# Output projection of a two-layer hybrid backbone: the left half accumulated feature block by feature block over all token tiles

## What was changed

In layer and stage order:

- The splits of feature blocks 0 and 1 (activation and left weight half) move ahead of the last gating step: on ScalarE before the last sigmoid, on VectorE before the last multiplication.
- `finish_cols(1)` moves from the end of the gating stage to behind the split of left block 3, and ScalarE awaits it before the weights of left block 4 instead of before all of them. The small reduction into `each_of_four` moves behind all splits.
- On TensorE all groups of the product (eight banks in layer 0, four in layer 1) are opened first. The left half then runs block by block, with all token tiles inside a block. The right half runs tile by tile as before. The left bank of a tile is announced as full by the first matmul of that tile's right half, so the order of announcements stays.

The number of matmuls, splits and bytes is unchanged.

```diff
--- before.py
+++ after.py
@@ -1185,11 +1185,25 @@
                             nc.scalar.activation(br_hi[:, c, 0:n_tok], (oT, bT, fT)[b][:, c, 0:n_tok], ACT.Copy)\
                                 .then_inc(br_hi_ready[l], 1)
 
+                def split_out(j, k):
+
+                    wait_out_weights(act_e, l, j, k)
+                    if j == 0:
+                        act_e.wait_ge(merged[l], KC + k + 1)
+                        nc.scalar.activation(h_hi_of[l][:, k, 0:n_tok], mT_of[l][:, k, 0:n_tok], ACT.Copy).then_inc(h_hi_ready[l], 1)
+                    if l == 0 and (j, k) == (0, 4):
+                        act_e.wait_ge(cols_ready, 2)
+                    w, high, _ = out_weights(l, j, k)
+                    nc.scalar.activation(high, w, ACT.Copy).then_inc(w_hi_ready[l], 1)
+
                 split_branch(0)
                 for b in range(3):
                     for dc in range(KC):
                         n = b * KC + dc
                         wait_full(act_e, l, "g", b, dc)
+                        if n == 3 * KC - 1:
+                            split_out(0, 0)
+                            split_out(0, 1)
                         if n >= 2:
                             wait_emptied(act_e, l, "y", (n - 2) // KC, (n - 2) % KC)
                         nc.scalar.activation(tmp2[:, n % 2, 0:n_tok], bank(l, "g", b, dc)[:, 0:n_tok], ACT.Sigmoid,
@@ -1206,16 +1220,10 @@
 
 
 
-                if l == 0:
-                    act_e.wait_ge(cols_ready, 2)
                 for j in range(2):
                     for k in range(KC):
-                        wait_out_weights(act_e, l, j, k)
-                        if j == 0:
-                            act_e.wait_ge(merged[l], KC + k + 1)
-                            nc.scalar.activation(h_hi_of[l][:, k, 0:n_tok], mT_of[l][:, k, 0:n_tok], ACT.Copy).then_inc(h_hi_ready[l], 1)
-                        w, high, _ = out_weights(l, j, k)
-                        nc.scalar.activation(high, w, ACT.Copy).then_inc(w_hi_ready[l], 1)
+                        if (j, k) > (0, 1):
+                            split_out(j, k)
                 wait_emptied(act_e, l, "y", 2, KC - 1)
                 for t in range(act):
                     if t >= 2:
@@ -1635,20 +1643,31 @@
                         ins.then_inc(psum_full, 1)
                         sum_chunks("y", b, dc)
 
+                def out_step(t, j, k):
+
+                    dst = bank(l, "out", t, j)
+                    _, high, low = out_weights(l, j, k)
+                    hi, lo = h_hi_of[l][:, k, tile(t)], m_lo_of[l][:, k, tile(t)]
+                    first = nc.tensor.matmul(dst, hi, high, start=k == 0, stop=False)
+                    nc.tensor.matmul(dst, hi, low, start=False, stop=False)
+                    return first, nc.tensor.matmul(dst, lo, high, start=False, stop=k == KC - 1)
+
                 for t in range(act):
                     for j in range(2):
-                        dst = group(l, "out", t, j)
-                        for k in range(KC):
-                            if t == 0:
-                                if j == 0:
-                                    pe.wait_ge(h_lo_ready[l], KC + k + 1)
-                                pe.wait_ge(w_lo_ready[l], len(IN_TILES) + 3 * KC + KC * j + k + 1)
-                            _, high, low = out_weights(l, j, k)
-                            hi, lo = h_hi_of[l][:, k, tile(t)], m_lo_of[l][:, k, tile(t)]
-                            nc.tensor.matmul(dst, hi, high, start=k == 0, stop=False)
-                            nc.tensor.matmul(dst, hi, low, start=False, stop=False)
-                            ins = nc.tensor.matmul(dst, lo, high, start=False, stop=k == KC - 1)
-                        ins.then_inc(psum_full, 1)
+                        group(l, "out", t, j)
+                for k in range(KC):
+                    pe.wait_ge(h_lo_ready[l], KC + k + 1)
+                    pe.wait_ge(w_lo_ready[l], len(IN_TILES) + 3 * KC + k + 1)
+                    for t in range(act):
+                        out_step(t, 0, k)
+                for t in range(act):
+                    for k in range(KC):
+                        if t == 0:
+                            pe.wait_ge(w_lo_ready[l], len(IN_TILES) + 3 * KC + KC + k + 1)
+                        first, ins = out_step(t, 1, k)
+                        if k == 0:
+                            first.then_inc(psum_full, 1)
+                    ins.then_inc(psum_full, 1)
                 transpose_late(2, act)
 
                 dst = group(l, "rt")
@@ -2213,11 +2232,25 @@
                             V.tensor_tensor((oT_lo, bT_lo, fT_lo)[b][:, c, 0:n_tok], (oT, bT, fT)[b][:, c, 0:n_tok],
                                             br_hi[:, c, 0:n_tok].bitcast(f32), ALU.subtract).then_inc(br_lo_ready[l], 1)
 
+                def split_out(j, k):
+
+                    wait_out_weights(dve, l, j, k)
+                    if j == 0:
+                        dve.wait_ge(h_hi_ready[l], KC + k + 1)
+                        V.tensor_tensor(m_lo_of[l][:, k, 0:n_tok], mT_of[l][:, k, 0:n_tok], h_hi_of[l][:, k, 0:n_tok].bitcast(f32), ALU.subtract)\
+                            .then_inc(h_lo_ready[l], 1)
+                    w, high, low = out_weights(l, j, k)
+                    dve.wait_ge(w_hi_ready[l], len(IN_TILES) + 3 * KC + KC * j + k + 1)
+                    V.tensor_tensor(low, w, high.bitcast(f32), ALU.subtract).then_inc(w_lo_ready[l], 1)
+
                 split_branch(0)
 
                 for b in range(3):
                     for dc in range(KC):
                         n = b * KC + dc
+                        if n == 3 * KC - 1:
+                            split_out(0, 0)
+                            split_out(0, 1)
                         wait_full(dve, l, "y", b, dc)
                         wait_emptied(dve, l, "g", b, dc)
                         if b == 0:
@@ -2235,20 +2268,16 @@
                         if l == 0:
                             for c, half in chunks_at(n):
                                 add_piece(1, c, half)
-                            if n in (2, 23):
-                                finish_cols(n // 12)
-                V.tensor_reduce(each_of_four, ident.rearrange("p (g e) -> p e g", e=NE), AX, ALU.add)
+                            if n == 2:
+                                finish_cols(0)
 
                 for j in range(2):
                     for k in range(KC):
-                        wait_out_weights(dve, l, j, k)
-                        if j == 0:
-                            dve.wait_ge(h_hi_ready[l], KC + k + 1)
-                            V.tensor_tensor(m_lo_of[l][:, k, 0:n_tok], mT_of[l][:, k, 0:n_tok], h_hi_of[l][:, k, 0:n_tok].bitcast(f32), ALU.subtract)\
-                                .then_inc(h_lo_ready[l], 1)
-                        w, high, low = out_weights(l, j, k)
-                        dve.wait_ge(w_hi_ready[l], len(IN_TILES) + 3 * KC + KC * j + k + 1)
-                        V.tensor_tensor(low, w, high.bitcast(f32), ALU.subtract).then_inc(w_lo_ready[l], 1)
+                        if (j, k) > (0, 1):
+                            split_out(j, k)
+                        if l == 0 and (j, k) == (0, 3):
+                            finish_cols(1)
+                V.tensor_reduce(each_of_four, ident.rearrange("p (g e) -> p e g", e=NE), AX, ALU.add)
 
                 dve.wait_ge(grow_loaded, 64 + 32 * l)
                 for t in range(act):
```

## The computation

```python
y_attn = attention(q, k_read, v_read) @ prm["w_mla_out"]
y_conv = short_conv(...) @ prm["w_conv_out"]
y_four = fourier_mix(...) @ prm["w_four_out"]
gates = jax.nn.sigmoid(proj[..., FOUR_END:] + prm["b_gate"])
g_a, g_c, g_f = jnp.split(gates, N_BRANCHES, axis=-1)
return (g_a * y_attn + g_c * y_conv + g_f * y_four) @ prm["w_out"]
...
x = x + g1x * rms_norm(yx, prm["g_post_mix"])
hx2 = modulate(rms_norm(x, prm["g_pre_ffn"]), sh2x, sc2x)
x = x + g2x * rms_norm(moe(hx2, prm), prm["g_post_ffn"])
```

## Baseline

| what | value |
|---|---|
| time, median of three runs (lowest to highest) | 1601.76 us (1597.4 to 1602.13) |
| profiled execution: its own time / span of its profile | 1598.37 us / 1596.4 us |
| TensorE (PE) busy, share of span | 1480.0 us, 93% |
| VectorE (DVE) busy | 947.3 us, 59% |
| ScalarE (ACT) busy | 616.2 us, 39% |
| GpSimd (POOL) busy | 322.8 us, 20% |
| granted TensorE clock, mean of the span | 0.967 of full |
| chain that ended last, share of the span | PE 77%, DVE 12%, DMA 5%, ACT 2% |

### One profiled run, no edit

How to read it: one execution, slowest core, us unless ns; L and a number is a source line. 1 busy time by engine, 2 the same in 40 slices (tenths; PEclk the granted TensorE clock), 3 DMA queues, 4 the chain that set the end, 5 groups by cost and what they waited for, 6 DMA issues and landing times.

```text
span 1596.4 us, 22869 instructions
## 1 busy us (share of the span) xinstructions
PE 1480.0 (93%) x7787; PEld 1054.9 (66%) x7787; DVE 947.3 (59%) x1624; ACT 616.2 (39%) x1047; POOL 322.8 (20%) x392
## 2 busy tenths in 40 slices
PE   5999998899988888999999995999899889999996
PEld 3678575688866765777777753876699675555553
DVE  1687889779986364777777757446656642122222
ACT  2332335433324333666666624533455521121121
POOL 3000000001212002555555546000001021111110
PEclk8999999999999989999999997999999989999998
DMA  9843340265585053899999964516256358999994
GB/s 339 283 166 128 132 159 1 84 218 200 199 301 213 30 238 135 305 368 360 365 371 370 375 232 166 197 60 237 79 177 219 115 222 339 372 414 414 414 416 166
DMA packets 119945, 382.38 MB, mean 240 GB/s; under 512 B 13538, under 2 KB 18098, under 8 KB 102208
## 3 DMA queue, kind: packets, MB, share of 16 engines
q1 hardware_dynamic: 104032, 352.08, 58.7%
q0 software_dynamic: 14480, 26.11, 4.8%
q10 hardware_dynamic: 1360, 3.23, 0.5%
HBM read 382.05 MB, written 21.06 MB: 253 GB/s over the span
## 4 chain that ended last, share of the span: by engine, by line
PE 77%; DVE 12%; DMA 5%; ACT 2%; issue 2%; SPq 1%; ACTq 0%; DVEq 0%; POOL 0%; POOLq 0%
PE ps L1388 9%; PE ps L1811 7%; PE ps L1781 6%; PE ps L1622 4%; PE ps L1623 4%; PE ps L1624 4%; PE ps L1755 4%; PE ps L1757 4%; PE ps L1756 4%; PE ps L1814 3%; PE ps L1744 3%; DMA ring<-in_w_up_e 3%; PE ps L1518 2%; PE ps L1519 2%; PE ps L1520 2%; PE ps L1829 2%
## 5 line engine op out<-in xcount | busy, mean ns | idle before, releaser
L2398 DVE TENSOR_TENSOR ring_lo<-ring,m_lo 128x1024 fp32r<-128x1024 f32 x128 | 156.2, 1223 | 13.2 <-ACT m_lo L1257 3.9
L1257 ACT ACTIVATE m_lo<-ring 128x1024 fp32r<-128x1024 f32 x128 | 135.5, 1061 | 42.2 <-PE ps L1757 31.8
L1622 PE MATMUL ps<-ring_lo,w_hi 128*128 128x512 f32 (+1 forms) x384 | 131.7, 343 | 4.7 <-DVE ring_lo L2198 4.5
L1986 DVE SCALAR_TENSOR_TENSOR Grow<-ring,small,Grow 128x512 f32<-128x512 f32 x182 | 131.1, 749 | 3.8
L1623 PE MATMUL ps<-h_lo,w_hi 128*128 128x512 f32 (+1 forms) x384 | 130.7, 340 | 0.0
L1781 PE MATMUL ps<-ring,oT_b 128*64 128x256 f32 x1088 | 124.9, 382 | 1.7 <-DMA ring<-in_w_up_e 1.7
L2422 DVE COPY head<-ps 128x128 f32<-128x128 f32 (+1 forms) x67 | 23.8, 355 | 163.5 <-PE ps L1793 163.5
L912 POOL TENSOR_TENSOR qkv<-qkv,head 128x512 f32<-128x512 f32 (+1 forms) x32 | 36.5, 1140 | 384.6 <-DVE head L2230 384.6
L1781 PEld LDWEIGHTS ps<-ring,oT_b 128*64 128x64 f32 x1088 | 75.2, 137 | 42.8 <-issue 6.7
L1755 PE MATMUL ps<-m_lo,oT_lo 128*128 128x512 f32 x256 | 103.4, 404 | 0.0
L1757 PE MATMUL ps<-m_lo,h_lo 128*128 128x512 f32 x256 | 100.6, 393 | 0.0
(11 more groups left out here) (361 smaller groups left out, 3354.6 us busy)
## 6 DMA issues: line engine op xcount, KB each, us to landing
ring<-in_w_gate_e SPq DMA_DIRECT2D x67, 1024.0 KB, 9.3
ring<-in_w_up_e SPq DMA_DIRECT2D x66, 1024.0 KB, 13.8
ring<-in_w_ada SPq DMA_DIRECT2D x34, 1024.0 KB, 5.5
qkv<-in_w_down_e SPq DMA_DIRECT2D x34, 1024.0 KB, 10.1
ring<-in_w_in SPq DMA_DIRECT2D x13, 2048.0 KB, 10.5
cT<-in_w_down_e SPq DMA_DIRECT2D x16, 1024.0 KB, 9.8
fT<-in_w_down_e SPq DMA_DIRECT2D x16, 1024.0 KB, 10.0
qkv<-in_w_in SPq DMA_DIRECT2D x7, 2048.0 KB, 10.1
```

What stands on the lines that cost most here:

```text
L1257: nc.scalar.activation(pair(e_hi, j), pair(gu[u], j), ACT.Copy).then_inc(e_hi_ready, 1)
L1622: nc.tensor.matmul(dst[:, 0:n_tok], hi, h_hi_of[l][:, k, 0:n_tok], start=k == 0, stop=False)
L1986: ins = V.scalar_tensor_tensor(into, w[:, k, :], by, into, ALU.mult, ALU.add)
L2398: V.tensor_tensor(pair(gu_lo[u], j), pair(gu[u], j), pair(e_hi, j).bitcast(f32), ALU.subtract).then_inc(e_lo_ready, 1)
```

## A guess before measuring

TensorE was taken as the path at both hand-overs from gating to output product, standing still for VectorE splits. Savings of 8.0 + 3.9 - 1.4 = 10.5 us gave 1591 us, range 1586 to 1597.

## Measured

Run time went down by 0.73%.

The changed kernel took 1588.03 us, median of four runs (1585.79 to 1590.32), beside 1600.24 us for the kernel before (now the median of four runs, where 1601.76 was that of three); the ratio is 0.9927, 95% interval 0.9913 to 0.9942, or 11.7 us less (9.3 to 13.9). Its profiled execution took 1587.24 us with a span of 1585.2 us, 11.2 us less than the span before.

What follows compares the result with a forecast made beforehand.

Steps and rivals of the forecast that it cites:

- The first bank: Layer 0's product before the change: first bank at the splits' pace, 9.2 us for 24 matmuls that need 5.4.
- Layer 0, forecast 8.0 us: Layer 0's output product: restart at 502.5, 192 matmuls at 0.227 us, end at 546.2 instead of 554.2, 8.0 us saved.
- Layer 1, forecast 3.9 us: Layer 1's output product: start near 1246.0 instead of 1248.05, end near 1268.0 instead of 1271.9, 3.9 us saved.
- The return in the tail, forecast 1.4 us: Behind layer 0's product: tiles 5.4 us apart, chain about 6 us per tile, last tile queues, some 1.4 us lost.
- The other side: ScalarE and VectorE delay last sigmoid and tail far more, expert stages absorb the rest, near 1603 us; no separate chance.

## Review

### Why the prediction was right

The forecast was 1591 us with a range of 1586 to 1597; 1588.03 us was measured, 11.7 us less by the ratio where 10.5 were forecast.

**The main cause.** The change took away the time in which TensorE stood still or was fed too slowly at the two hand-overs from gating to output product. From the last gating matmul to the last matmul of the product, layer 0 went from 52.7 to 45.3 us and layer 1 from 26.2 to 22.5 us: 11.1 of the 11.2 us between the two profiles' spans. Of these, 5.6 us are shorter stalls ahead of the product (5.22 to 1.51 and 2.30 to 0.41 us), and 5.5 us come from a product that runs at the pace of the matmuls from its start (47.4 to 43.8 and 23.9 to 22.1 us). Before, VectorE needed 1.2 us in layer 0 (0.94 in layer 1) to split one block of activation and weights, one token tile gave TensorE only 0.68 us of work on it at the full clock (three matmuls 0.227 us apart), and VectorE split nothing before the gating had ended.

**Neither half is enough.** With the new loop order alone the kernel became 3.4 us shorter (0.9979, 0.9966 to 0.9991), with the early splits and late conditioning alone 3.8 us (0.9976, 0.9960 to 0.9991); together 11.7. In the stretches it is 2.3 and 3.6 us against 11.1, so some 5 us come only with both. With the moves alone TensorE started at once and then waited inside the first bank, which lasted 12.0 us for 5.4 us of matmuls: VectorE's list of splits still set when that bank could end. With the order alone there was work enough behind each split, but the stalls of 5.23 and 2.30 us stayed, and matmuls behind them ran at the low clock, which cost 1.5 us in layer 0 and 1.6 in layer 1. So about 3 of the 5 us are that clock.

**The first bank, forecast to run before at the pace of the splits and not of the matmuls.** That was right for when the bank ended: its last split was done at 515.04 us, 0.14 us before the matmul that needed it, and with the moves alone, at the full clock, the bank still waited for splits. It was not the whole of it: for 5 of its 9.2 us the matmuls stood back to back at half the clock, 1.28 us for a block against 1.20 us for its split. The forecast did not speak of the clock.

**Layer 0, forecast 8.0 us, measured 7.4.** The forecast was a restart 1.0 us behind the gating and 192 matmuls at the full pace. The pace was right: 43.8 us from restart to end, 192 times 0.227 being 43.6. The restart was mis-sized: the stall is 1.51 us. The last multiplication started 0.47 us behind the last gating matmul's end, because the early splits stand ahead of it on VectorE; the forecast had it start at once. It took 0.68 us, and TensorE took up work 0.36 us after it had ended.

**Layer 1, forecast 3.9 us, measured 3.7.** Four banks are opened there, so the product need not wait for the last multiplication. It restarted 0.41 us behind the gating, on the first split, at 1238.82 us, while that multiplication started only at 1239.53.

**The return in the tail, forecast 1.4 us, measured none.** Tiles were to finish 5.4 us apart against a chain of about 6 us per tile, so the last was to queue. The step that failed is the size of that chain. ScalarE squared the right halves of the last three tiles at 536.32, 541.76 and 547.20 us, 5.44 us apart and thus no slower than the tiles came; the last of these squares started 0.04 us behind the tile's last matmul, as in the kernel before. The 5.44 us were made of 4.2 us from square to residual and 1.1 us for the other half's square and copy, much as before the change. The round trip of the norm ahead of the mixture of experts, for which some 0.7 of the 6 us were left, added 0.2 us, because its long square ran on ScalarE (543.04 to 544.08) while VectorE was still on its way to the residual (until 545.92). TensorE waited 5.53 us behind the product, before and after. The margin was next to nothing, so by this reckoning a slightly longer chain would have brought some of the return that was forecast.

**The sum.** 7.4 + 3.7 - 0 = 11.1 us against 8.0 + 3.9 - 1.4 = 10.5: two terms a little smaller, the third absent. The misses, 0.6 and 0.2 us one way and 1.4 the other, partly cancel, so the sum is closer than its terms.

**The other side.** The forecast's way to a longer time was that ScalarE and VectorE would delay the last sigmoid and the tail by far more. It came to half a microsecond in layer 0's stall and to nothing in the tail.

**What the forecast left open.** It gave no price for the late conditioning by itself and said only that the splits would not starve TensorE even with the conditioning steps between. That held. Put back ahead of the product, with the rest of the change kept, the conditioning left the stall at 1.51 us and the time at 1588.09 us (one run): blocks 0 and 1, split early, gave TensorE work until about 509.0 us, and block 2 was split by 506.7, the conditioning of 2.3 us included. Without the early splits but with the conditioning late, the stalls were 3.15 and 2.07 us and the two stretches 4.9 us longer (one run).

### What to carry to other kernels

Where a product waits for operands that another engine prepares block by block, compare the preparation of one block with the work that one block gives: if that work is less for a single output tile, run the blocks outside and several tiles inside, as far as banks allow. Prepare the first blocks under the stage before as well: here each of the two alone gave about a third of what both gave. Once there is slack of several blocks, side work on the preparing engine that is shorter than the slack need no longer be moved out of the way.

### What the runs showed of the hardware

A VectorE subtraction with both operands in SBUF took 1.76 to 1.78 us instead of 0.68 where GpSimd's addition (SBUF to SBUF) was running: in layer 0 of the changed kernel, with the moves alone and with the splits put back behind. In the last of these the subtraction ahead of it had started before the addition (502.20 against 502.36 us), the addition then took 1.65 us, where 1.26 were enough in the kernel before, and the next subtraction, started at 502.80, ended at 504.56. The Trainium skill, SBUF — State Buffer, section "Who interferes with whom", says that VectorE with two SBUF inputs and a GpSimd instruction that reads SBUF share a read port as an exclusive lock, so that the one that starts first blocks the other; the trace agrees, 1.08 us of delay. In the kernel before, the same addition met a small conditioning step instead:

```profile
502.33 1.26 POOL L912 TENSOR_TENSOR qkv<-qkv,head 128x512 f32<-128x512 f32 x1 [6.87 <-DVE head L2230]
...
502.45 1.17 DVE L1951 SCALAR_TENSOR_TENSOR small<-small 128x16 f32<-128x16 f32 x1
```

That step took 0.17 us in the changed kernel, where it ran after the addition, so 1.0 us of the old stall of 5.22 us went there. What VectorE does right behind the last multiplication therefore matters: with the early splits the delay fell on the split of block 2, which was not due yet, and cost nothing; with the splits behind it fell on the first split and lengthened the stall.

The granted clock did not follow the length of the stall alone. Behind a stall of 2.30 us in layer 1 it stayed at 1.00 (2.4 GHz) in the kernel before, where TensorE then worked in pieces at the pace of the splits. Behind the same 2.30 us with the order alone, and behind 2.07 us with the splits behind, it fell to 0.50 (1.2 GHz; 0.53 to 0.62 as the mean of 2 us) little more than a microsecond after the restart, although TensorE was then fully busy, and cost 1.6 us each time. Behind 3.15 us in layer 0 (the splits behind) it stayed at 1.00. In stalls of 5.2 us it fell to 0.50 shortly before the restart. What tells these cases apart was not tried. Stalls of 0.41 and 1.51 us were followed by the full clock in all profiles.
